# RMS norms of a hybrid decoder trunk: squares added over the row pieces on GpSimd before the sum over partitions

## What was changed

GpSimd adds the squares of the eight pieces as they come: the first two into an f32 accumulator, the next ones onto it, and the last into the bf16 tile of the last square. TensorE then sums that one tile over partitions, with one matmul for each block. The squares of the down projection rotate through 3 tiles in place of 8, the pre-norm's squares are made piece by piece instead of in pairs, and the latencies that the generators yield are changed.

```diff
-            def stats(src, regs, half):
+            def acc_add(A, d, src, reg):
+                if d == 0:
+                    A["prev"] = (src, reg)
+                    return
+                a, ra = A["a"], A["ra"]
+                if d == 1:
+                    p0, rp = A["prev"]
+                    op("pool", lambda e: e.tensor_tensor(out=a[:, :], in0=p0, in1=src, op=ALU.add), [rp, reg], [ra])
+                elif d < KC - 1:
+                    op("pool", lambda e: e.tensor_tensor(out=a[:, :], in0=a[:, :], in1=src, op=ALU.add), [ra, reg], [ra])
+                else:
+                    op("pool", lambda e: e.tensor_tensor(out=src, in0=a[:, :], in1=src, op=ALU.add), [ra, reg], [reg])
+                    A["sum"] = (src, reg)
+                    busy[A["i"]] = False
+
+            def stats(A, half):
+                src, reg = A["sum"]
                 out = []
                 for (b0, bn) in BLK:
                     pb, pr, pi = pa()
-                    for k in range(KC):
-                        mm(pb[:, 0:bn], onesm[:, :], src[:, k, b0:b0 + bn], k == 0, k == KC - 1,
-                           [regs[k], r_const], [pr], k == KC - 1)
+                    mm(pb[:, 0:bn], onesm[:, :], src[:, b0:b0 + bn], True, True, [reg, r_const], [pr], True)
...
             def g_pre(...):
-                    for d in range(0, KC, 2):
-                        act(xn[:, d:d + 2, :], xs[s][:, d:d + 2, :], AF.Square, r_x[s][d:d + 2], squares[d:d + 2])
-                        yield (0, 1.2)
-                rs, rr = stats(sqsrc, squares, False)
-                yield (1.9, 3.6)
+                    A = acc_new()
+                    for d in range(KC):
+                        act(xn[:, d, :], xs[s][:, d, :], AF.Square, [r_x[s][d]], [squares[d]])
+                        acc_add(A, d, xn[:, d, :], squares[d])
+                        yield (0, 1.3 if d < KC - 1 else 2.2)
+                rs, rr = stats(A, False)
+                yield (0.25, 3.6)
...
             def g_post(...):
-                rs, rr = stats(sq, r_sq, half)
-                yield (1.9, 3.6)
+                rs, rr = stats(getA()["A"], half)
+                yield (0.25, 3.6)
...
             def g_down(...):
-                        act(sqF[:, d, b0:b0 + bn], pb[:, 0:bn], AF.Square, [pr], [r_sqF[d]], nowaw=True)
+                        act(sq[:, b0:b0 + bn], pb[:, 0:bn], AF.Square, [pr], [rsq], nowaw=True)
...
                             wdone(ws)
-                        yield (2.57, 0.9 if (d == KC - 1 and b0) else 0)
+                            acc_add(A, d, sq[:, :], rsq)
+                        yield (2.57, 2.4 if (d == KC - 1 and b0) else 0)
...
             # output projection of the mixer
-                            yield (1.87, 1.2 if d == KC - 1 else 0)
+                            acc_add(A, d, xnM[:, d, :], r_sq[d])
+                            yield (1.87, 2.4 if d == KC - 1 else 0)
...
             # after each residual piece of the post-norm before a mixer
                         act(xnM[:, d, :], xs[s][:, d, :], AF.Square, [r_x[s][d]], [hk["r"][d]])
+                        acc_add(hk["A"], d, xnM[:, d, :], hk["r"][d])
...
             # the same in the post-norm behind a mixer, for the pre-norm of the second half-step
                         act(xnM[:, d, :], xs[s][:, d, :], AF.Square, [r_x[s][d]], [r_sq[d]])
+                        acc_add(hk["B"], d, xnM[:, d, :], r_sq[d])
```

More of the change, by code:

```diff
@@ L379, in build_program @@
         obF = sb("obF", [P, KC, NB], F32)
-        sqF = sb("sqF", [P, KC, NB], BF16)
+        sqF = [sb(f"sqF{i}", [P, NB], BF16) for i in range(3)]
+        accb = [sb(f"acc{i}", [P, NB], F32) for i in range(2)]
         wslot = [sb(f"w{i}", [P, WSLOT], BF16) for i in range(NW)]
@@ L477, in body @@
             r_obF = [Reg(f"obF{k}") for k in range(KC)]
-            r_sqF = [Reg(f"sqF{k}") for k in range(KC)]
+            r_sqF = [Reg(f"sqF{k}") for k in range(3)]
+            r_acc = [Reg(f"acc{k}") for k in range(2)]
             r_w = [Reg(f"w{i}") for i in range(NW)]
@@ L529, in wdone, with acc_new @@
                 w_issue(s)
-            def stats(src, regs, half):
+            busy = [False, False]
+            def acc_new(i=1):
+                assert not busy[i]
+                busy[i] = True
+                return {"a": accb[i], "ra": r_acc[i], "i": i, "prev": None}
+            def acc_add(A, d, src, reg):
[14 more added lines that the diff above has]
+                src, reg = A["sum"]
                 out = []
@@ L544, in stats, with g_pre @@
                 return rs, rr
-            def g_pre(s, l, i, xn, getregs, sqsrc, squares):
-                if squares is None:
+            def g_pre(s, l, i, xn, getregs, A):
+                if A is None:
                     squares = getregs()
-                    sqsrc = xn
-                    for d in range(0, KC, 2):
-                        act(xn[:, d:d + 2, :], xs[s][:, d:d + 2, :], AF.Square, r_x[s][d:d + 2], squares[d:d + 2])
-                        yield (0, 1.2)
-                rs, rr = stats(sqsrc, squares, False)
-                yield (1.9, 3.6)
+                    A = acc_new()
[5 more added lines that the diff above has]
+                yield (0.25, 3.6)
                 regs = getregs()
@@ L561, in g_pre, with g_post @@
                         yield (0, 1.7)
-            def g_post(s, l, i, ob, r_ob, sq, r_sq, half, hook):
-                rs, rr = stats(sq, r_sq, half)
-                yield (1.9, 3.6)
+            def g_post(s, l, i, ob, r_ob, getA, half, hook):
+                rs, rr = stats(getA()["A"], half)
+                yield (0.25, 3.6)
                 for d0 in range(0, KC, 2):
@@ L597, in g_gateup, with g_down @@
                         yield (1.87, 0)
-            def g_down(l, wh):
+            def g_down(l, wh, hold):
+                A = hold["A"] = acc_new(0)
                 for d in range(KC):
+                    sq, rsq = rot("sqF", sqF, r_sqF)
                     w, rw, ws = wnext(wdn_d[l, wh, d], WSLOT)
@@ L661, in t_glu @@
                     dma("pool", poolw[:, :, :], poolw_d[l], [], [r_plw], d_plw)
-                    yield from g_pre(s, l, 2, xnM, xregs, xnM, hk["r"])
+                    yield from g_pre(s, l, 2, xnM, xregs, hk["A"])
                     A_scr.recarve()
@@ L997, in t_out @@
                     r_sq = [A_xnM.reg(f"sqM{d}") for d in range(KC)]
-                    hk["sq"] = r_sq
+                    A = acc_new()
                     for pi_ in range(4):
@@ L1010, in t_out @@
                                 pf(ip)
-                            yield (1.87, 1.2 if d == KC - 1 else 0)
+                            acc_add(A, d, xnM[:, d, :], r_sq[d])
+                            yield (1.87, 2.4 if d == KC - 1 else 0)
                         wdone(ws)
                     def sqhook(d):
+                        if d == 0:
+                            hk["B"] = acc_new()
                         act(xnM[:, d, :], xs[s][:, d, :], AF.Square, [r_x[s][d]], [r_sq[d]])
-                    yield from g_post(s, l, 3, ob, r_ob, xnM, r_sq, False, sqhook)
+                        acc_add(hk["B"], d, xnM[:, d, :], r_sq[d])
+                    yield from g_post(s, l, 3, ob, r_ob, lambda: {"A": A}, False, sqhook)
                 return t_glu, t_proj, t_att, t_conv, t_ln, t_pool, t_out
@@ L1071, in mk_pre @@
                     if wh == 0:
-                        return g_pre(s, l, 0, xnF, lambda: r_xnF, None, None)
-                    return g_pre(s, l, 4, xnF, lambda: r_xnF, xnM, hk_of[(s, l, g)]["sq"])
+                        return g_pre(s, l, 0, xnF, lambda: r_xnF, None)
+                    return g_pre(s, l, 4, xnF, lambda: r_xnF, hk_of[(s, l, g)]["B"])
                 pre = S.add(f"pre{n_}", mk_pre, 0, [prev, gu_p])
@@ L1078, in body @@
                 gu = S.add(f"gu{n_}", lambda l=l, wh=wh: g_gateup(l, wh), 1, [pre, dn_p])
-                dn = S.add(f"dn{n_}", lambda l=l, wh=wh: g_down(l, wh), 1, [gu, post_p])
+                hold = {}
+                dn = S.add(f"dn{n_}", lambda l=l, wh=wh, hold=hold: g_down(l, wh, hold), 1, [gu, post_p])
                 if wh == 0:
@@ L1086, in hook @@
                             hk["r"] = [A_xnM.reg(f"xsq{k}") for k in range(KC)]
+                            hk["A"] = acc_new()
                         act(xnM[:, d, :], xs[s][:, d, :], AF.Square, [r_x[s][d]], [hk["r"][d]])
-                    post = S.add(f"post{n_}", lambda s=s, l=l, hook=hook: g_post(s, l, 1, obF, r_obF, sqF, r_sqF, True, hook),
+                        acc_add(hk["A"], d, xnM[:, d, :], hk["r"][d])
+                    post = S.add(f"post{n_}", lambda s=s, l=l, hook=hook, hold=hold: g_post(s, l, 1, obF, r_obF, lambda: hold, True, hook),
                                  0, [dn, out_p])
@@ L1115, in hook2 @@
                                     dma("sp", xs[s][:, dd, :], x_d[g + 2, dd], [], [r_x[s][dd]], d_x[s][dd])
```

(2 more changed lines are left out.)

## The computation

```python
def rms_norm(x, g):
    xf = x.astype(jnp.float32)
    y = xf * lax.rsqrt(jnp.mean(xf * xf, axis=-1, keepdims=True) + RMS_EPS)
    return (y * g.astype(jnp.float32)).astype(x.dtype)

def trunk_layer(...):
    h = x + 0.5 * rms_norm(swiglu(rms_norm(x, norm_g[0]), f1g, f1u, f1d), norm_g[1])
    z = rms_norm(h, norm_g[2]) @ w_in
    ...                       # window attention, conv module, pooling mixer
    h = h + rms_norm(mix, norm_g[3])
    y = h + 0.5 * rms_norm(swiglu(rms_norm(h, norm_g[4]), f2g, f2u, f2d), norm_g[5])
```

## Baseline

| | before |
|---|---|
| median of 3 runs | 5518.65 us (5510.76 to 5583.91) |
| profiled execution: time; span of the slowest core | 5509.61 us; 5507.9 us |
| granted TensorE clock, cores | 0.984 to 0.986 |
| TensorE busy | 5218.9 us (95%), 44152 matmuls |
| VectorE / ScalarE busy | 2086.1 us (38%) / 2397.3 us (44%) |
| GpSimd busy | 665.9 us (12%), 1236 instructions |
| DMA, mean rate | 124 GB/s |
| chain that ended last | PE 83%, DVE 6%, ACT 5%, issue 4% |

### Its profile

One profiled execution on the slowest core, in us unless ns is written; L12 is line 12 of the kernel. 1 busy time (PEld: TensorE's weight loads), 2 busy tenths in 40 slices (PEclk: granted clock), 3 DMA queues, 4 the chain that ended last, 5 costly groups with the idle time before them and its releaser, 6 DMA issues.

```text
span 5507.9 us, 118594 instructions; the slowest of 8 cores (5492.2 to 5507.9 us)
## 1 busy us (share of the span) xinstructions
PE 5218.9 (95%) x44152; PEld 4212.6 (76%) x44152; DVE 2086.1 (38%) x4102; ACT 2397.3 (44%) x4994; POOL 665.9 (12%) x1236
## 2 busy tenths in 40 slices
PE   6999999999999999999999999999999999999994
PEld 5777887778877788787887778877788777887783
DVE  2344324443244422544334443344423444234431
ACT  1465334553245623546335462354523545236541
POOL 1111111101111011110111101101011011110110
PEclk9999999999999999999999999999999999999997
DMA  7866887768867688686996868867688667886687
GB/s 135 130 108 102 137 141 114 116 106 137 138 107 124 108 135 136 104 132 101 171 169 102 128 104 139 137 106 119 109 139 135 111 109 121 139 133 108 107 145 139
DMA packets 255548, 685.34 MB, mean 124 GB/s; under 512 B 94992, under 2 KB 103056, under 8 KB 254800
## 3 DMA queue, kind: packets, MB, share of 16 engines
q0 software_dynamic: 201984, 645.94, 72.7%
q1 hardware_dynamic: 53008, 31.82, 2.8%
HBM read 1312.33 MB, written 20.96 MB: 242 GB/s over the span
## 4 chain that ended last, share of the span: by engine, by line
PE 83%; DVE 6%; ACT 5%; issue 4%; DMA 1%; DVEq 0%; ACTq 0%; SPq 0%
PE pb L440 83%; ACT xnM L443 1%; DVE scr L449 1%; ACT sg L443 1%; DVE tmp L452 1%; ACT L443 1%; DVE x L449 1%; ACT PT L443 1%; DVE hT L449 1%; DVE Rt L449 1%; DVE xnM L452 1%; DVE mixT L449 1%; DVE rstd L449 0%; DMA identb<-c_ident 0%; ACT rstd L443 0%
## 5 line engine op out<-in xcount | busy, mean ns | idle before, releaser
L440 PE MATMUL pb<-xnF,w 128*128 128x272 bf16 x22528 | 2712.9, 281 | 79.0 <-DVE hT L449 48.9
L440 PEld LDWEIGHTS pb<-xnF,w 128*128 128x128 bf16 x22528 | 2204.2, 98 | 543.6 <-issue 103.9
L449 DVE TENSOR_TENSOR hT<-sg,pb 128x272 bf16<-128x272 f32 x1408 | 608.1, 437 | 2312.2 <-PE pb L440 1342.8
L440 PE MATMUL pb<-hT,w 128*128 128x272 bf16 x11264 | 1317.9, 279 | 4.4 <-DVE hT L449 4.4
L440 PEld LDWEIGHTS pb<-hT,w 128*128 128x128 bf16 x11264 | 1101.0, 98 | 211.0 <-issue 8.6
L443 ACT ACTIVATE sg<-pb 128x272 f32<-128x272 f32 x1472 | 566.8, 396 | 1491.8 <-PE pb L440 1428.3
L158 POOL DMA_DIRECT2D w<-wgu x704 | 372.3, 529 | 2925.5 <-PE pb L440 2924.6
L443 ACT ACT_TABLE_LOAD x353 | 452.9, 1283 | 205.9 <-PE pb L440 151.7
L443 ACT ACTIVATE sqF<-pb 128x272 bf16<-128x272 f32 x512 | 203.5, 398 | 761.7 <-PE pb L440 761.7
L452 DVE SCALAR_TENSOR_TENSOR xnF<-x,gTs,rstd 128x544 bf16<-128x544 f32 x256 | 181.0, 779 | 440.7 <-ACT rstd L443 440.7
L440 PE MATMUL pb<-xnM,w 128*128 128x272 bf16 x2816 | 347.1, 279 | 0.0
(11 more groups left out here) (102 smaller groups left out, 3102.6 us busy)
## 6 DMA issues: line engine op xcount, KB each, us to landing
w<-wgu POOLq DMA_DIRECT2D x704, 512.0 KB, 6.3
w<-wdn POOLq DMA_DIRECT2D x256, 704.0 KB, 8.9
w<-win POOLq DMA_DIRECT2D x96, 512.0 KB, 6.5
w<-wout POOLq DMA_DIRECT2D x64, 512.0 KB, 5.4
x<-x SPq DMA_DIRECT2D x32, 272.0 KB, 15.3
y<-x SPq DMA_DIRECT2D x32, 272.0 KB, 9.8
kso<-sk SPq DMA_DIRECT2D x4, 960.0 KB, 27.8
vso<-sv SPq DMA_DIRECT2D x4, 960.0 KB, 33.1
```

Source lines behind the costliest of these rows:

```text
L440: op("pe", lambda e: e.matmul(out, lhsT=lhsT, rhs=rhs, start=start, stop=stop, **kw), rd, wr, mark=mark)
L449: op("dve", lambda e: e.tensor_tensor(out=out, in0=a, in1=b, op=o), rd, wr, nowaw=nowaw)
```

## Measured

The edit cost 5.1% of the run time.

The change made the kernel slower: 5806.47 us median of 4 runs, against 5551.28 us for the kernel before in the 4 runs beside it; the ratio is 1.051, 95% interval 1.0429 to 1.0592. In some executions of either kernel the cores of a die run at a lower clock and take longer (6413.99 us once after the change); the medians count them, and the ratio doesn't. The profiled execution took 5811.48 us.

What follows compares the result with a forecast made beforehand. The prediction took TensorE, busy 95% of the span, as the bound. 134 us saved, less 25 us in mixer norms and 30 us for slowed vector work and reordering, gave about 80 us net: 5435 us, range 5370 to 5500.

Steps and rivals of the forecast that it cites:

- What the change removes: TensorE's ones matmuls, sixteen per norm: 1344 of 1536 go, at 120 ns each, worth 161 us if every norm paid.
- the other 80 norms: All norms but the mixers' first ones: other work fills the added latency, saving 80 x 14 x 120 ns = 134 us.
- The term for the mixers' pre-norms: First norm of each of 16 mixers: from 0.3 us gained to 2.5 us lost each, say 25 us lost.
- The price of 0.9 us for an add of 1.4 us: Mixer pre-norms, with GpSimd's add at 1.96 times VectorE's: about 0.9 us lost each, 15 us.
- every term: Whole kernel: 134 us saved, 25 us lost in mixer norms, 30 us off for slowed vector work and reshuffled tasks.
- The rival that was named: 32 norm tails: adds waiting for squares delay weight loads, starving TensorE 8 us each, 256 us, about 5640 us; slower 0.06.

## Looking back

### Why the prediction was wrong

It forecast 5435 us, a gain of 80 us; the kernel lost 5.1 per cent (ratio 1.051). The main cause: in 16 of the 96 norms, the mixers' pre-norms, TensorE now stands idle 7.2 us for GpSimd's sum (115.0 us in all; before, 35.0 us for the squares), and while it waits its clock falls to the lower level for some us. After some of these waits, on six of the eight cores, the clock then stood at 0.81 for some 120 us. With these 16 norms alone put back to sixteen matmuls the ratio was 1.0069: on the slowest core they carried 4.4 of the 5.1 per cent, about 243 us. On core 7, which was never at 0.81, putting them back won 109 us (5657.2 to 5548.1).

- **What the change removes was right.** 1344 matmuls of 120 ns went, 161 us of TensorE time. It bounded the gain and the trace bears it out: 192 ones matmuls are left of 1536.

- **The step that failed first: the other 80 norms were said to have other work to fill the added latency.** For 32 of them there is none. At the end of a down projection the scheduler lets both the post-norm and the next gate/up projection start only when the down task is done, with the latency it yields, now 2.4 us. So TensorE waits 92.9 us there (2.9 us each) where it waited 0.1 us, to save 32 x 14 x 120 ns = 54 us. Putting these norms back too took the ratio from 1.0069 to 0.9868, two per cent, about 111 us, no less than the mixers' 16 norms cost on core 7: 39 us are the wait less the matmuls, and of the rest, slower vector work and clock (from 0.976 to 0.986), the shares were not measured. The wait could be read ahead of the run: in the code by which task comes after which, in the trace before by the 0.1 us of idle time before the ones matmuls on sqF, where the last square was just covered by ones matmuls on the earlier squares, which went. For the remaining 48 norms the step held but for the kernel's very first: with only these changed the kernel gained 1.3 per cent, 73 us of the 81 us of matmuls.

- **The term for the mixers' pre-norms was mis-sized.** It was put at between 0.3 us gained and 2.5 us lost for each, 25 us in all. By the two timelines TensorE was held up 4.3 us before (from 201.97, where it reached the ones matmuls, to its next work at 206.29) and 7.65 us after (from 932.08 to 939.73): 3.3 us more, 53 us for 16. Half of it is the adds behind the last squares, as forecast: at 1.21 us each they made the sum ready 2.14 us after the squares, within the 0.8 to 3.7 us allowed. (The price of 0.9 us for an add of 1.4 us is a slip; the same chain gives 1.05 us.) The other half was missing: the last squares themselves end 4.77 us after TensorE has reached the place, where it was 3.12 us. The adds slow the chain that feeds them: the last pair of residual pieces comes 5.45 us after the one before it (927.04 to 932.49) instead of 4.58 us, and its squares end 4.36 us after that instead of 3.50 us, since VectorE's operations beside an add take longer. The Trainium skill, "GPSIMD Engine Reference", section "Key points", says that GpSimd shares its SBUF interfaces with VectorE and contends with VectorE instructions that have two SBUF inputs; the trace agrees: the scaling of scr rose from 779 to 1354 ns, while hT, with one input in PSUM, stayed at 437 ns.

- **The step that failed most: every term was priced at one clock.** Idle time of TensorE was taken to cost its own length. A run with useless matmuls in place of the waits, which ended no wait sooner, took the ratio from 1.051 to 1.016 and the clock from between 0.926 and 0.961 to 0.98: 3.5 of the 5.1 per cent, about 190 us, were clock, and the rest was for the most part time spent waiting and in slower vector work, less the matmuls saved. What the level of 0.81 costs is seen inside one execution: cores 5 and 7 waited the same 92.9 us for sqF, and 115.0 and 114.9 us for xnM, but core 5 had a clock of 0.926 and 5809.9 us, core 7, without that level, one of 0.961 and 5657.2 us: 153 us.

- **The rival that was named, adds holding back weight loads in GpSimd's queue, didn't happen.** TensorE waited 1.4 us in all for weights after the change (1.0 us for wgu, 0.4 us for wdn), and the weights landed about as fast (6.0 us for wgu, 6.3 before; 9.4 us for wdn, 8.9 before). The kernel became slower, as this rival had it, but for another reason.

- **GpSimd's work in itself is a small part.** All 672 adds put beside the kernel before, their sums unused, gave 1.0072. The Trainium skill, "GPSIMD Engine Reference", section "Elementwise — side-by-side cycle accounting", puts GpSimd's add at 1.96 times VectorE's, for 2048 elements; here, for 544, it was 1277 ns beside 719 ns, 1.78 times.

Why the clock goes on to 0.81 on some cores after such a wait, and why not on others with the same waits, no run settles. Nor is it shown that the wait alone brings that level on: on core 5 it came after the first eight of the sixteen waits and after none of the last eight, and in one execution of the kernel before with the adds put beside it, their sums unused, core 2 went to 0.81 at 67 us, ahead of any such wait. What the runs show is that in the profiled executions with the waits filled, or with the mixers' pre-norms put back, no core was at that level.

### What to carry to other kernels

A matmul that runs inside a wait is not a cost, and may be what keeps the clock up; before TensorE's work is moved to another engine, look at each place by itself, for what else TensorE can do between the last input and the sum. Look also at which tasks the scheduler holds back until this one is over: a longer latency is only covered if some other task may start before it ends. Where some sites turn a gain into a loss, change the others alone: here the 48 norms that other work covers gave 1.3 per cent.

### What the runs showed of the hardware

- After an idle stretch of about 7 us, with the clock falling to its lower level and back, the granted clock settled at 0.81 for some 120 us on cores 4 and 5, as on cores 0 and 1 in the same execution (0.82 over 950 to 1070 us), while cores 2 and 3, of the same die as 0 and 1, ran at 0.96 in that stretch. On core 5 this followed eight of sixteen such waits; after the ninth the clock was 0.98 over the next 99 us. The kernel before has eight cores of dense matmuls and a clock of 0.984 to 0.986.
- The Trainium skill, "TensorE: Matmul & The Clock Gate", Part 1, describes a peak-current limiter that takes a whole die to 13/16 of the clock; the level of 0.81 agrees, but here it came and went by pairs of cores.
- GpSimd's add of 128x544 takes 1.21 us undisturbed and 1.28 us on average in the largest group of the mixers' norms (1.68 us for their first add); whether its tiles were f32 or bf16 made little difference (1277 and 1290 ns).
- The means above hide the size of the contention. In the trace after, VectorE's residual add took 717 ns where no GpSimd add ran beside it and 1.4 us on average where one did for most of its time (88 of 384); of hT's 1408, 128 ran beside an add, and they took 434 ns, the others 438.
